# Half of a prefix's depthwise convolution as diagonal fp32 matmuls on TensorE, one matmul group for an RMS sum, and a reordered front of a hybrid decoder layer

### What does this kernel compute?

```python
z = jnp.einsum('bsd,de->bse', x, w_in) + b_in               # one input projection
xr, gate, q, k, v = jnp.split(z, SPLITS, axis=-1)
x_ext = jnp.concatenate([conv_hist, xr], axis=1)
xc = conv_b
for j in range(4):                                         # causal depthwise convolution
    xc = xc + x_ext[:, j:j + s] * conv_w[j]
r = sigmoid(blockdiag(xc, w_a) + b_a)
i = sigmoid(blockdiag(xc, w_x) + b_x)
a = exp(-8 * r * softplus(-lru_lambda))
u = sqrt(1 - a * a) * (i * xc)
h_t = a_t * h_(t-1) + u_t                                  # scan over the sequence
y_lru = gelu(gate) * h
y_attn = sliding_window_attention(rope(q), rope(k), v, sinks)   # window 128
mixed = concat([rms_norm(y_lru), rms_norm(y_attn)])
h1 = layer_norm(ALPHA * x + mixed @ w_out + b_out)
y = layer_norm(ALPHA * h1 + (silu(h1 @ w_gate) * (h1 @ w_up)) @ w_down)
```

### What does the change do?

In the prefix and the first main tile, every second chunk's convolution is done as four accumulating fp32 matmuls against diagonal matrices of the taps, and VectorE only adds the bias from PSUM. The three columns of convolution history are copied by ScalarE straight from PSUM. In each main tile the squares of the four chunks are added on VectorE, and four matmuls sum them, where sixteen with an opening and a closing one stood. The matmuls against zeros that opened each attention output are gone. The bias row and the small decode inputs are loaded later, the copies of the decode caches earlier. Two gate projections of the first main tile, and the second main tile's recurrent input projection, are moved ahead.

```diff
+        def conv_pe(T, c):
+            if T == 0:
+                pe.wait_ge(*i_v["diag"])
+            pe.wait_ge(*l_a[T, c, "XE"])
+            for j in range(4):
+                m = pe.matmul(xr_ps(T, c), diag[j][c], slot_of(T, c).xe[:, j:j + 512], start=j == 0, stop=j == 3)
+            m.then_inc(*l_p.tick(T, c, "CV"))
...
-        def ssq_open(T):
-            nt = n_of(T)[2]
-            pe.matmul(ssq_ps(T), zero_f[:, 0:nt], ones_f[:, 0:8], start=True, stop=False)
-
-        def sum_sq(T, c):
...
-            for s in range(nsub):
-                m = pe.matmul(ssq_ps(T)[:, 2 * s:2 * s + 2], sl.y1[:, s * nt:(s + 1) * nt], ones_f[:, 0:2],
-                              start=False, stop=False)
+        def sum_sq(T):
...
+                pe.wait_ge(*l_v[T, 3, "QA"])
+                for s in range(nsub):
+                    m = pe.matmul(ssq_ps(T)[:, 2 * s:2 * s + 2], gates[0][:, s * nt:(s + 1) * nt], ones_f[:, 0:2], start=True, stop=True)
+            m.then_inc(*l_p.tick(T, "SSQ"))
...
+                    if h == 0:
+                        conv_pe(u // 2, 2 * (u % 2) + 1)
...
+            pe.wait_ge(*xt_lane(M0 + 1)[M0 + 1])
+            for c in range(4):
+                pe.wait_ge(*(l_a[M0, c, "GE"] if c < 2 else l_a[M0, 3, "TI"]))
+                proj_fm(M0 + 1, c, c * 128, xr_ps(M0 + 1, c), "XR")
             pe.wait_ge(*a_v[M0, 3, 1, "SCL"])
...
-                pe.matmul(ob[:, 0:260], zero_b[:, 0:128], zero_b[:, 0:260], start=True, stop=False)
...
-                              start=False, stop=ib == 1 and g == 3)
+                              start=ib == 0 and g == 0, stop=ib == 1 and g == 3)
...
+                    ac.copy(sl.xe[:, 0:3], hist[:, (T - 1) % 2, c, :]).then_inc(*l_a.tick(T, c, "HX"))
+                ac.activation(hist[:, T % 2, c, :], xr_ps(T, c)[:, 509:512], AF.Identity, bias=fm(C_BXR + c)).then_inc(*l_a.tick(T, c, "HS"))
...
+            if T <= M0 and T != SMP and c % 2:
+                ve.wait_ge(*l_p[T, c, "CV"])
+                ve.tensor_scalar(sl.xc, xr_ps(T, c), fm(C_CONVB + c), None, ALU.add).then_inc(*l_v.tick(T, c, "C3"))
+                return
...
+        def sq_add(T, c):
+            ve.wait_ge(*l_a[T, c, "YQ"])
+            if c > 1:
+                ve.wait_ge(*l_v[T, c - 1, "QA"])
+            ve.tensor_tensor(gates[0], gates[0], sq_of(T, c), ALU.add).then_inc(*l_v.tick(T, c, "QA"))
...
         ve.wait_ge(*i_v["kz"])
-        ve.wait_ge(*c_vrow.all())
         front()
...
+        sp.wait_ge(*xt_lane(1)[1])
         sp.dma_start(out=vrow[:], in_=vrow_d[0].partition_broadcast(128)).then_inc(*c_vrow.tick())
...
+        sp.dma_start(out=ks[:, 0:124, :], in_=ck[:, 4:128, :]).then_inc(*d_out.tick("ksc"))
+        sp.dma_start(out=vs[:, 0:124, :], in_=cv[:, 4:128, :]).then_inc(*d_out.tick("vsc"))
         sp.wait_ge(*l_p[M0, "SSQ"])
```

More of the change, by code:

```diff
@@ L64 @@
 MIXL = (7, 8, 15, 16)
-SQS = (8, 9, 16, 17)
+SQ_ADD = (9, 16, 16)
+SUMS = 17
 LN2_STAT = (2, 2, 3, 4)
@@ L184, in emit @@
     vaug = sb("vaug", [128, 5, 2, 65], BF16)
-    hist = sb("hist", [128, 4, 3])
+    hist = sb("hist", [128, 2, 4, 3])
     hcar = sb("hcar", [128, 4])
@@ L211, in emit @@
     xT_smp = h1T[:, 6, :].rearrange("p (k n) -> p k n", n=NS)
+    diag = [[mixT[:, 2 * j + c // 2, 256:512].bitcast(F32) for c in range(4)] for j in range(4)]
     h1T_s = h1T[:, 7, :].rearrange("p (k n) -> p k n", n=NS)
@@ L249, in slot_of, with sq_of @@
         return (smp_slot if T == SMP else main_slot if T > M0 else pre_slot)[c]
+    def sq_of(T, c):
+        return gates[c] if c < 2 and T != SMP else slot_of(T, c).y1
     def yat_of(n, s):
@@ L387, in lru_gates @@
             pe.matmul(i_ps(T, c), wxb_sb[:, c, :], sl.xb, start=True, stop=True).then_inc(*l_p.tick(T, c, "I"))
-        def ssq_open(T):
-            nt = n_of(T)[2]
-            pe.matmul(ssq_ps(T), zero_f[:, 0:nt], ones_f[:, 0:8], start=True, stop=False)
-        def sum_sq(T, c):
+        def sum_sq(T):
             _, nsub, nt = n_of(T)
-            sl = slot_of(T, c)
-            pe.wait_ge(*l_a[T, c, "YQ"])
-            for s in range(nsub):
-                m = pe.matmul(ssq_ps(T)[:, 2 * s:2 * s + 2], sl.y1[:, s * nt:(s + 1) * nt], ones_f[:, 0:2],
-                              start=False, stop=False)
[L400 to L404, removed]
+            if T == SMP:
+                for c in range(4):
+                    pe.wait_ge(*l_a[T, c, "YQ"])
+                    m = pe.matmul(ssq_ps(T)[:, 0:2], slot_of(T, c).y1, ones_f[:, 0:2], start=c == 0, stop=c == 3)
+            else:
+                pe.wait_ge(*l_v[T, 3, "QA"])
+                for s in range(nsub):
+                    m = pe.matmul(ssq_ps(T)[:, 2 * s:2 * s + 2], gates[0][:, s * nt:(s + 1) * nt], ones_f[:, 0:2], start=True, stop=True)
+            m.then_inc(*l_p.tick(T, "SSQ"))
         def qkv_proj(T, s, q):
@@ L430, in front_xr @@
                 pe.wait_ge(*xt_lane(T)[T])
-            if c >= 2:
-                pe.wait_ge(*l_a[T, c - 2, "XE"])
+            if c == 3:
+                pe.wait_ge(*l_v[T, 1, "C3"])
+            elif c == 2:
+                pe.wait_ge(*l_a[T, 0, "XE"])
             elif T:
-                pe.wait_ge(*l_a[T - 1, c + 2, "XE"])
+                pe.wait_ge(*(l_v[T - 1, 3, "C3"] if c else l_a[T - 1, 2, "XE"]))
             proj_fm(T, c, c * 128, xr_ps(T, c), "XR")
@@ L493, in side @@
                 pe.wait_ge(*q_a[NT_PRE - 1, 3, "KTC"])
[L494 to L497, removed]
+                sum_sq(T)
                 pe.wait_ge(*l_a[T, 3, "TI"])
@@ L565, in front @@
                     side(4 * u + h)
+                    if h == 0:
+                        conv_pe(u // 2, 2 * (u % 2) + 1)
+                    if u + 1 == NU:
+                        pe.wait_ge(*(l_v[M0, 3, "C3"] if h else l_a[M0, 2, "XE"]))
+                        proj_fm(M0, h, 512 + h * 128, gt_ps(M0, h), "GT")
                 for h in range(2):
@@ L568, in front @@
                         front_xr((u + 1) // 2, 2 * ((u + 1) % 2) + h)
[L569 to L574, removed]
+                if u + 2 == NU:
+                    for c in (2, 3):
+                        pe.wait_ge(*a_a[M0, 12 + c, "EXP"])
                         proj_fm(M0, c, 512 + c * 128, gt_ps(M0, c), "GT")
@@ L579, in front @@
             lru_gates(M0, 3)
+            pe.wait_ge(*xt_lane(M0 + 1)[M0 + 1])
+            for c in range(4):
+                pe.wait_ge(*(l_a[M0, c, "GE"] if c < 2 else l_a[M0, 3, "TI"]))
+                proj_fm(M0 + 1, c, c * 128, xr_ps(M0 + 1, c), "XR")
             pe.wait_ge(*a_v[M0, 3, 1, "SCL"])
[L581 to L584, removed]
+            sum_sq(M0)
+            pe.wait_ge(*l_a[M0 + 1, 0, "XE"])
+            proj_fm(M0 + 1, 0, 512, gt_ps(M0 + 1, 0), "GT")
             for s in range(4):
@@ L630, in mix @@
                 pe.wait_ge(*q_a[n, 3, "KTC"])
-                ssq_open(n)
             for c in range(4):
-                if k == SQS[c]:
-                    sum_sq(n, c)
                 if k == GATE[c]:
                     lru_gates(n, c)
-            if k == SQS[3]:
-                ssq_close(n)
+            if k == SUMS:
+                sum_sq(n)
             if ATT_AT <= k < ATT_AT + 8:
@@ L743, in proj @@
         def proj(n, before):
-            pe.wait_ge(*xt_lane(n)[n])
-            for c in range(4):
-                if before > M0:
+            if before > M0:
+                pe.wait_ge(*xt_lane(n)[n])
+                for c in range(4):
                     pe.wait_ge(*f_v[before - 1, 1, c, "DN"])
[L749 to L752, removed]
+                    proj_fm(n, c, c * 128, xr_ps(n, c), "XR")
             for dh in range(2):
@@ L758, in proj @@
             for c in range(4):
-                pe.wait_ge(*l_a[n, c, "XE"])
-                proj_fm(n, c, 512 + c * 128, gt_ps(n, c), "GT")
+                if before > M0 or c:
+                    pe.wait_ge(*l_a[n, c, "XE"])
+                    proj_fm(n, c, 512 + c * 128, gt_ps(n, c), "GT")
             for s in range(2):
@@ L809, in xr_evac @@
         def xr_evac(T, c):
-            ac.wait_ge(*l_p[T, c, "XR"])
+            sl = slot_of(T, c)
+            ac.wait_ge(*l_p[T, 3 if T == SMP else c, "XR"])
             if T > 0:
                 ac.wait_ge(*l_v[T - 1, c, "U1"])
-            elif T == SMP:
-                ac.wait_ge(*l_p[T, 3, "XR"])
-            ac.activation(slot_of(T, c).xc, xr_ps(T, c), AF.Identity, bias=fm(C_BXR + c)).then_inc(*l_a.tick(T, c, "XE"))
+                ac.wait_ge(*l_a[T - 1, c, "HS"])
+            elif T == 0:
+                ac.wait_ge(*i_v["kz"])
+            if T != SMP:
+                if T == M0:
+                    ac.wait_ge(*c_flag.all())
+                    ac.activation(sl.xe[:, 0:3], hist[:, (T - 1) % 2, c, :], AF.Identity, scale=flag[:, 0:1]).then_inc(*l_a.tick(T, c, "HX"))
+                else:
+                    ac.copy(sl.xe[:, 0:3], hist[:, (T - 1) % 2, c, :]).then_inc(*l_a.tick(T, c, "HX"))
```

(62 more changed lines are left out.)

26 lines of the change are left out of this document (5 added, 21 removed).

### What does the profiler show before the change?

How to read it: one execution, slowest core, us unless ns; L and a number is a source line. 1 busy time by engine, 2 the same in 40 slices (tenths; PEclk the granted TensorE clock), 3 DMA queues, 4 the chain that set the end, 5 groups by cost and what they waited for, 6 DMA issues and landing times.

```text
span 1917.1 us, 27993 instructions; the slowest of 8 cores (1904.2 to 1917.1 us)
## 1 busy us (share of the span) xinstructions
PE 1588.2 (83%) x8430; PEld 738.9 (39%) x8430; DVE 1336.1 (70%) x2545; ACT 768.6 (40%) x1280; POOL 118.5 (6%) x82
## 2 busy tenths in 40 slices
PE   2546564479799989988998899899989999996994
PEld 0212221144344444443444345444534444443531
DVE  1887898767665886588568847883887388746525
ACT  1776766735322542254234423541453155313100
POOL 2200002000100010001000100020002000100000
PEclk9766676679899999999999999999999999997997
DMA  9997971263533254335423542355144614531532
GB/s 173 148 130 100 117 96 49 25 113 92 175 120 91 82 186 138 73 92 189 137 60 104 197 131 47 115 187 144 46 128 163 170 33 136 176 113 58 177 94 82
DMA packets 92986, 224.54 MB, mean 117 GB/s; under 512 B 16708, under 2 KB 36292, under 8 KB 92104
## 3 DMA queue, kind: packets, MB, share of 16 engines
q1 hardware_dynamic: 63272, 180.82, 30.2%
q0 software_dynamic: 29568, 41.93, 17.7%
HBM read 246.88 MB, written 37.10 MB: 148 GB/s over the span
## 4 chain that ended last, share of the span: by engine, by line
PE 54%; DVE 23%; issue 13%; ACT 6%; DMA 3%; DVEq 1%; ACTq 0%; POOL 0%; SPq 0%; POOLq 0%
PE ps L704 16%; PE ps L666 10%; PE ps L681 9%; PE ps L722 5%; DVE lt L1108 4%; PE ps L376 4%; DVE bnst L1410 2%; DVE lt L1156 2%; PE ps L412 2%; DVE hs_sb L1108 2%; PE ps L599 2%; DMA w_in_sb<-w_in 2%; DVE xh L1108 2%; DVE wgu L1108 2%; PE ps L398 1%
## 5 line engine op out<-in xcount | busy, mean ns | idle before, releaser
L666 PE MATMUL ps<-h1T,wgu 128*128 128x512 bf16 x1408 | 354.7, 394 | 27.8 <-DVE hs_sb L1108 17.4
L681 PE MATMUL ps<-h1T,wgu 128*128 128x512 bf16 x1408 | 343.1, 384 | 0.0
L704 PE MATMUL ps<-wdn,hidT 128*128 128x512 bf16 x1408 | 318.0, 379 | 0.0
L666 PEld LDWEIGHTS ps<-h1T,wgu 128*128 128x128 bf16 x1408 | 135.5, 101 | 199.8 <-issue 71.5
L681 PEld LDWEIGHTS ps<-h1T,wgu 128*128 128x128 bf16 x1408 | 140.0, 99 | 171.2 <-issue 13.3
L704 PEld LDWEIGHTS ps<-wdn,hidT 128*128 128x128 bf16 x1408 | 132.0, 98 | 159.2 <-issue 14.7
L998 ACT ACTIVATE hs_sb<-ps 128x512 f32<-128x512 f32 x176 | 104.3, 593 | 200.5 <-PE ps L666 136.8
L1108 DVE SCALAR_TENSOR_TENSOR xh<-xh,st,vrow_sb 128x1024 f32<-128x1024 f32 (+1 forms) x132 | 168.7, 1283 | 7.6 <-DVE st L1432 0.5
L1108 DVE SCALAR_TENSOR_TENSOR hs_sb<-hs_sb,ps 128x512 f32<-128x512 f32 x176 | 120.2, 683 | 76.0 <-ACT hs_sb L998 60.0
L1108 DVE SCALAR_TENSOR_TENSOR xh<-xh,ps 128x512 f32<-128x512 f32 (+1 forms) x66 | 40.9, 681 | 171.1 <-PE ps L704 123.0
L1108 DVE SCALAR_TENSOR_TENSOR hidT<-hs_sb,ps 128x512 bf16<-128x512 f32 x176 | 120.9, 687 | 38.5 <-DVE hs_sb L1108 19.8
(11 more groups left out here) (234 smaller groups left out, 2145.4 us busy)
## 6 DMA issues: line engine op xcount, KB each, us to landing
wgu<-wgu_b SPq DMA_DIRECT2D x176, 512.0 KB, 4.0
wdn<-wdn_b SPq DMA_DIRECT2D x176, 256.0 KB, 2.7
xh<-xmain SPq DMA_DIRECT2D x32, 512.0 KB, 5.4
yp<-xh SPq DMA_DIRECT2D x32, 512.0 KB, 5.8
wgu_b<-w_gu POOLq DMA_DIRECT2D x6, 1536.0 KB, 35.6
xh<-xpreT POOLq DMA_DIRECT2D x8, 1024.0 KB, 25.4
hidT<-xmainT POOLq DMA_DIRECT2D x8, 1024.0 KB, 14.0
vrow_sb<-vrow SPq DMA_DIRECT2D x1, 3204.0 KB, 19.8
```

What stands on the lines that cost most here:

```text
L666: m = pe.matmul(bG[:, :], wgu[:, sl, 0, k, :], h1T[:, k, :], start=k == 0, stop=k == 7)
L681: m = pe.matmul(bU[:, :], wgu[:, sl, 1, k, :], h1T[:, k, :], start=k == 0, stop=k == 7)
L704: m = pe.matmul(ps[s][:, :], hidT[:, f, s * 128:(s + 1) * 128], wdn[:, i % 4, f2, :], start=f == 0, stop=f == NF - 1)
```

### How fast was the old version?

| | before |
|---|---|
| median of 3 runs | 1919.71 us (1918.29 to 1920.57) |
| profiled execution | 1918.62 us, span of the profiled core 1917.1 us |
| cores, shortest and longest span | 1904.2 and 1917.1 us |
| TensorE busy | 1588.2 us, 83% |
| VectorE busy | 1336.1 us, 70% |
| ScalarE busy | 768.6 us, 40% |
| chain that ended last | TensorE 54%, VectorE 23%, issue 13%, ScalarE 6%, DMA 3% |

### Faster or slower?

Change in run time: -1.7%.

The changed kernel takes 1887.45 us (median of 4 runs, 1887.0 to 1888.08) where the kernel before takes 1920.14 us in the same comparison: the ratio is 0.983 (95% interval 0.981 to 0.985), 33 us less. The prediction was 1810 us. The profiled core's span is 1885.8 us.

A forecast was written before the change was run, and what follows sets the result against it. VectorE was taken to limit the front, TensorE the rest with VectorE close behind. Savings of 42 + 8 + 45 + 9 + 4 = 108 us from 1919.7 gave 1812; predicted 1810 us, 8 times in 10 between 1765 and 1855.

The forecast's parts named there:

- Main tiles: Main tiles: sums of squares and zero matmuls lighten TensorE, less VectorE's adds and returning waits; 45 us counted.
- up to 72 us go: Main tiles, TensorE: 34 us waiting and 30 us work at the sums, 16 us zero matmuls, less 8 us remaining.
- Front: Front, to about 400 us: VectorE is the limit and loses 40 us of convolution and 12 us of copies; 42 counted.
- 10 us of allowance: Front: of 52 us taken off VectorE only 42 us counted, as gates behind the fp32 matmuls come later.
- has room: Front: ScalarE takes over the small history copies and was said to have room for them.
- The price of an fp32 matmul: Front, TensorE: 72 fp32 matmuls of 512 columns, each assumed four bf16 passes of 0.38 us or less, fitting its idle half.
- First transfers freed from the bias row: Start of the front: without the 3.2 MB bias row in the first transfers, TensorE starts some 8 us sooner.
- Copies of the decode caches issued earlier: Main tiles: the weight wait of 8.7 us behind the cache copies goes; 9 us in the sum.
- The second main tile's projection moved ahead of the first output projection: Around the first output projection: the projection ahead of it gives 4 us.
- The slower case that was named: Low-clock fp32 matmuls lengthen each of 18 front steps by 5 us, VectorE eats main-tile gain: about 1935 us; slower, chance 0.04.

The follow-up runs named there:

- the control: The changed kernel with one weight cast instead of two behind each of prefix tiles 4 to 6, the other three after the last tile: 1885.2 us, ratio 0.980.

### Why the prediction of 1810 us was wrong

The main cause of the measured outcome: the kernel is 33 us faster because its front ends 30 us sooner and the first main tile no longer waits for its weights (10 us), and it is no faster than that because the main tiles go at VectorE's pace, so that what was taken off TensorE at the RMS sums gave nothing and the adds that replaced it on VectorE cost time. The run that shows it put the RMS sums back on TensorE, with their 32 us of matmuls and their 35 us of waiting for ScalarE, and took the adds off VectorE: the gate/up stretches of tiles 2 to 7 (each from a tile's first gate matmul to its first down matmul) fell together from 630.6 to 614.1 us, and on every one of the eight cores by at least 14 us.

- **Main tiles, forecast 45 us less, measured 9 us more; the step that failed.** The forecast added up 34 us of waiting and 46 us of work at the sums and at the zero matmuls, said that "up to 72 us go" from TensorE, and gave back 27 us for VectorE. A wait on the engine that is ahead is no gain: TensorE waited at the sums because VectorE and ScalarE were behind, and without that wait it waited for VectorE at the next gate matmuls, 46.8 us instead of 17.4. What counts is VectorE's own sum. In the mean of the eight cores it was busy 535 us of the six stretches' 620 before, 544 of 631 after, and 531 of 611 with the adds gone and the sums back on TensorE: it stands idle 80 to 87 us each time, so the stretches move with its work, while TensorE had 559, 542 and 554 us to do. Per tile three adds of 0.69 us came and eight history copies of 0.16 to 0.17 us went; the rest of the 9 us is a few operations that took longer. The zero matmuls are another matter: with the sums as before, these matmuls gone and the history copies off VectorE, the six stretches took 7.5 us less than before, and which of the two gave that was not separated.
- **Front, forecast 42 us less in the steps, measured 18; mis-sized.** VectorE's work was forecast well: 52 us counted, of which 42 were taken as gain, and 51.7 us gone. (One part of the count was a little high: a scale of 0.54 us and three multiply-adds of 0.75 us against one pass of 0.68 us make 2.1 us, 38 us for 18 chunks and not 40.) The step that failed is that a step of the front takes as long as VectorE works, with 10 us of allowance. VectorE had been busy 81% of the front, and a step is a loop through all three engines: gates on TensorE, tanh and exp on ScalarE, a square root on ScalarE, the scan on VectorE. As VectorE became shorter, its waits for the square root grew (22.5 to 43.0 us over the front) and a new wait for the convolution came (25.7 us); ScalarE's wait for the gates went from 10.9 to 42.6 us, as these now stood behind the fp32 matmuls. With three of four taps left out, and the weight casts moved out of the way of the prefix rows, the kernel took 1874.1 us against 1885.2 us with the casts moved alone: the matmuls' own time takes some 10 us back. With the convolution on VectorE again the kernel took 1899.7 us, so the diagonal matmuls are worth 12 us as they stand. The rest of the missing time, some 24 us, no run separated. The traces show two candidates. One is ScalarE, which is now the busiest engine of the front (258.9 of 347.9 us), though the forecast said that it "has room". The other, which the forecast did not count, is transfers: behind the first evacuation the profiled core's TensorE stood 8.5 us for columns of the input weights, 8.8 us for the rows of the second main tile's projection and 6.5 us for prefix rows, and its ScalarE 5.7 us for the bias row, none of which the kernel before had.
- **The price of an fp32 matmul was right.** Four bf16 passes were assumed. The eight records of one convolution (four fp32 matmuls of 512 columns) took 3.67 us at full granted clock (1.00 from 29.8 to 33.3 us), sixteen bf16 matmuls of 512 columns 3.62 us, 0.23 us each and well under the 0.38 us that was allowed for a pass; where the granted clock was lower (0.56 from 50.1 to 56.4 us) the eight took 6.50 us. The Trainium skill, "FP8 and Floating Point Precision", section "TensorE Precision Notes", gives true FP32 four passes through the array; the trace agrees, 3.67 us beside 3.62 us.
- **First transfers freed from the bias row, forecast 8 us, measured 12 us at the first evacuation.** The direction was right, but with the transfers alone changed 5 us of 11 were left at the end of the front. The start moved, and later transfers did not: ScalarE stood 11.1 us for the bias row, which had been put behind the others, and TensorE 15.4 us for columns of the input weights at the projection of the decode rows, which began at 71.7 us where it had begun at 70.0 us. In the changed kernel they stood 5.7 and 8.5 us, and that projection began at 68.9 us.
- **Copies of the decode caches issued earlier, forecast 9 us, measured 10 us.** The first gate/up stretch fell from 107.0 to 96.6 us, and to 97.6 us with the transfers alone changed; the 8.7 us wait for weights is gone in both.
- **The second main tile's projection moved ahead of the first output projection, forecast 4 us, measured about 1 us.** On the slowest core the stretch from the first output projection to the first gate matmul took as long as before (42.9 us), and in its new place the projection waited 8.8 us for its rows and kept TensorE for 9.9 us ahead of the sums, which had been ready 5.7 us. With it put back the eight cores' median front ended 1.4 us sooner and the stretch behind was 2.6 us longer; the total did not move (1886.3 us).

The terms as measured: 30 us at the end of the front, 10 us in the first tile, and 9 us lost in the other tiles, 31 us of span. The slower case that was named, fp32 matmuls at the low clock that lengthen a step, did not come: the granted clock in the front rose from 0.68 to 0.82 with the added matmuls.

### What carries over to other kernels?

Before counting a removed wait as a gain, ask which engine the waiting one would wait for next: where two engines are busy nearly all of a stretch (here TensorE 91% and VectorE 83%), add up the work of the one that is behind, with the stretch's own rows, and expect the other's savings to turn into waiting. In a loop that passes through several engines, taking work off the busiest one brings only what the next chain leaves, and the new work must not stand ahead of something that the loop waits for. A transfer or a projection issued early is placed on its engine's queue ahead of everything behind it, so ask whether its data can be there by then; and when a start moves forward, look for the next transfer that the earlier work will run into. Read all cores before explaining a few microseconds on one: here the front of the changed kernel ended up to 14 us apart on its eight cores.

### What did the runs show of the hardware that was not expected?

VectorE operations with two SBUF inputs took up to four times as long while GpSimd added the output bias to the next tile's residual. In the changed kernel's tile at 1346 us both of them were stretched that had GpSimd's add beside them, 2.88 and 2.05 us where the operation takes 0.69 us (timeline, start and duration):

```profile
1411.52 2.34 POOL L1654 TENSOR_TENSOR xh<-xh,vrow_sb 128x1024 f32<-128x1024 f32 x1 [110.27 <-DMA xh<-xmain]
1411.53 2.88 DVE L1138 SCALAR_TENSOR_TENSOR lt<-lt 128x512 f32<-128x512 f32 x1
...
1417.37 2.35 POOL L1654 TENSOR_TENSOR xh<-xh,vrow_sb 128x1024 f32<-128x1024 f32 x1 [3.51 <-DMA xh<-xmain]
...
1418.22 2.05 DVE L1138 SCALAR_TENSOR_TENSOR lt<-lt 128x512 f32<-128x512 f32 x1
```

In the kernel before one operation of the same tile was stretched, to 2.09 us. Over 420 to 1760 us the 28 scans took 41.3 us before and 46.5 us after, and the 56 multiplies 45.3 and 47.3 us, without a change in their shapes: a scan took 1.28 us, but 3.04 to 3.09 us where GpSimd's add ran beside it, three of them before and six after. Other operations were hit less, as the product of gate and scan in half of the chunks (`lt<-pg_sb,lt`), which went from 19.0 to 15.1 us. In the mean of the eight cores the scans in the gate/up stretches of tiles 2 to 7 take the same, 40.4 us before and 40.5 us after. So the collisions explain little of why the main tiles became slower, and nothing of why they became shorter with the sums back on TensorE: the operations that are hit (scans, multiplies, products and mask products) take 128 us of VectorE in both kernels, in the mean of the eight cores. The Trainium skill, "SBUF — State Buffer", section "Who interferes with whom", says that a VectorE instruction with two SBUF inputs contends with a GpSimd instruction that reads SBUF; the trace agrees, 2.88 us beside 0.69 us. In the lines above GpSimd had waited for the residual's transfer, so where that lands would decide which operations are hit; no run here took that apart.

The granted clock of TensorE is the other point. Over the front it rose from 0.68 to 0.82 of full speed when fp32 matmuls were added, so that a part of their time came back from the projections: of twelve prefix projection pairs (sixteen matmuls) read from the timeline in each kernel between 55 and 290 us, eight took 4.8 to 6.0 us before and three 4.6 to 5.3 us after; the others took 3.6 us. Leaving three taps out lowered it again, to 0.78 against 0.84 in the control.
